# Twelve expert dots of the first token tile moved to GpSimd, their product pairs released by a count, picks and one-hot groups dealt out anew

## The diff under test

Twelve dots of the first tile, two in each of the units 2 to 7, go to GpSimd and ScalarE (`xg[:, 0]`, the tokens of the first tile, is scaled for it by ScalarE beforehand). VectorE is left with 144 of the 156 dots. A product of four pieces is now two halves; each waits for a semaphore that VectorE raises immediately ahead of one of its next two dots, and before it waited for a dot to be done. The plan counts a buffer with such products as held for 6 steps, before 4.5. Pick steps may now stand behind any VectorE dot: units 0 and 7 to 8 take more, units 2 and 9 fewer, and eleven steps leave the second tile. VectorE's eleven one-hot groups stand at even distances in units 9 to 11, and the late keys are turned one unit earlier. The diagonal's scratch buffer is doubled.

```diff
-DVE_GROUP_AT = {at: n for n, at in enumerate([(10, k) for k in (0, 1, 5, 6, 10, 11, 15)] + [(11, k) for k in (1, 5, 6, 10)])}
+DVE_GROUP_AT = {at: n for n, at in enumerate([(9, k) for k in (1, 5, 9, 14)] + [(10, k) for k in (1, 5, 9, 14)] + [(11, k) for k in (1, 5, 9)])}
...
-STEPS_BY_UNIT = {0: 13, 1: 16, 2: 20, 7: 18, 8: 8, 9: 16, 10: 0, 11: 0}
+STEPS_BY_UNIT = {0: 20, 1: 16, 2: 16, 8: 13, 9: 0, 10: 0, 11: 0}
 
 def on_pool(u, k):
-    return u >= PH and k in (2, 7, 12) and (u, k) not in ((8, 2), (11, 12))
+    if u < PH:
+        return 3 <= u < PH - 1 and k in (4, 11) or u == PH - 1 and k in (6, 11) or u == 2 and k in (5, 11)
+    return k in (2, 7, 12) and (u, k) not in ((8, 2), (11, 12))
...
-def quiet(u, k):
-    return on_pool(u, k) or on_pool(u, k - 1) or on_pool(u, k - 2)
+def next_dots(n):
+    return [m for m in range(n + 1, min(n + 6, len(EARLY))) if not on_pool(*EARLY[m]) and not on_pe(*EARLY[m])][:2]
...
+HALVES = [(n, half) for n in range(len(EARLY)) if on_pool(*EARLY[n]) for half in range(2)]
+HALF_AT = [next_dots(n)[half] for n, half in HALVES]
...
+FREE_AT = [n + (6 if on_pool(*EARLY[n]) else 3.5 if on_pe(*EARLY[n]) else 0) for n in range(len(EARLY))]
 def slot_order():
-    freed = sorted(range(len(EARLY)), key=lambda n: n + (4.5 if on_pool(*EARLY[n]) else 3.5 if on_pe(*EARLY[n]) else 0))
+    freed = sorted(range(len(EARLY)), key=lambda n: FREE_AT[n])
...
-        open_at = [k for k in range(PTOP) if (3 <= k < 10 if u == 0 else not quiet(u, k) and not on_pe(u, k)) and (u != 7 or k < 11) and (u != 8 or k > 9)]
+        open_at = [k for k in range(PTOP) if (u > 0 or k > 2) and not on_pe(u, k) and not on_pool(u, k)]
...
-        def products(n):
-            pool.wait_ge(u_in[SLOT[n]], u_count(n))
-            for c in range(NWIDE):
-                if c % 2 == 0:
-                    pool.wait_ge(dot_ok, dve_dots(*EARLY[n + 1 + c // 2]))
+        def products(n, half):
+            if half == 0:
+                pool.wait_ge(u_in[SLOT[n]], u_count(n))
+            pool.wait_ge(beside, HALVES.index((n, half)) + 1)
+            for c in range(2 * half, 2 * half + 2):
                 cols = u_ring[:, SLOT[n], WIDE * c:WIDE * c + WIDE]
-                last = nc.gpsimd.tensor_tensor(cols, cols, xg[:, 1, WIDE * c:WIDE * c + WIDE], ALU.mult)
-            last.then_inc(prod_ok, 1)
+                last = nc.gpsimd.tensor_tensor(cols, cols, xg[:, EARLY[n][0] // PH, WIDE * c:WIDE * c + WIDE], ALU.mult)
+            if half:
+                last.then_inc(prod_ok, 1)
...
+            freed = FREED[n - RING_U] if n >= RING_U else 0
+            while n >= N_FEW + RING and halves_done < len(HALVES) and HALF_AT[halves_done] <= FREE_AT[freed]:
+                if halves_done == 0:
+                    pool.wait_ge(xn2_ok, 2)
+                products(*HALVES[halves_done])
+                halves_done += 1
...
-                if on_pool(*EARLY[FREED[n - RING_U] - 1]):
-                    products(FREED[n - RING_U] - 1)
-                pool.wait_ge(dot_ok, dve_dots(*EARLY[FREED[n - RING_U]]))
+                pool.wait_ge(dot_ok, dve_dots(*EARLY[freed]))
...
+            if w == 9:
+                nc.scalar.activation(xg[:, 0], xg[:, 0], ACT.Copy, scale=stat[:, 3, 6:7]).then_inc(xn2_ok, 1)
...
-            if k in (6, 11) and on_pool(c, k - 4):
-                sum_of(c, k - 4)
+            if c >= PH and k in (6, 11) and on_pool(c, k - 4) or c < PH and k > 4 and k != PTOP and on_pool(c, k - 5):
+                sum_of(c, k - 4 if c >= PH else k - 5)
...
+            if PTOP * c + k in HALF_AT:
+                dve.sem_inc(beside, 1)
             if not on_pool(c, k) and not on_pe(c, k):
                 dot(c, k)
```

More of the change, by code:

```diff
@@ L144 @@
 N_FEW = 2 * PTOP
+HALVES = [(n, half) for n in range(len(EARLY)) if on_pool(*EARLY[n]) for half in range(2)]
+HALF_AT = [next_dots(n)[half] for n, half in HALVES]
+assert HALF_AT == sorted(set(HALF_AT))
+FREE_AT = [n + (6 if on_pool(*EARLY[n]) else 3.5 if on_pe(*EARLY[n]) else 0) for n in range(len(EARLY))]
 def slot_order():
-    freed = sorted(range(len(EARLY)), key=lambda n: n + (4.5 if on_pool(*EARLY[n]) else 3.5 if on_pe(*EARLY[n]) else 0))
+    freed = sorted(range(len(EARLY)), key=lambda n: FREE_AT[n])
     slots = []
@@ L268, in build @@
     rows_t = at("rows_t", 32, [P, 2, NK, P])
-    diag_st = at("diag_st", 48, [P, P])
+    diag_st = at("diag_st", 49, [P, 2, P])
     ident_r = at("ident_r", 48.5, [P, P])
@@ L434, in build @@
     prod_ok = sem("prod_ok")
+    beside = sem("beside")
     rt_pe = sem("rt_pe")
@@ L667, in gather @@
             return pool.indirect_dma_start(dst, None, table, bass.IndirectOffsetOnAxis(ap=idx_all[:, PTOP * unit + k:PTOP * unit + k + 1], axis=0))
-        def products(n):
-            pool.wait_ge(u_in[SLOT[n]], u_count(n))
-            for c in range(NWIDE):
-                if c % 2 == 0:
-                    pool.wait_ge(dot_ok, dve_dots(*EARLY[n + 1 + c // 2]))
+        def products(n, half):
[3 more added lines that the diff above has]
+            for c in range(2 * half, 2 * half + 2):
                 cols = u_ring[:, SLOT[n], WIDE * c:WIDE * c + WIDE]
-                last = nc.gpsimd.tensor_tensor(cols, cols, xg[:, 1, WIDE * c:WIDE * c + WIDE], ALU.mult)
-            last.then_inc(prod_ok, 1)
+                last = nc.gpsimd.tensor_tensor(cols, cols, xg[:, EARLY[n][0] // PH, WIDE * c:WIDE * c + WIDE], ALU.mult)
+            if half:
+                last.then_inc(prod_ok, 1)
+        halves_done = 0
         for n, (u, k) in enumerate(EARLY):
@@ L689, in _ @@
                 wait(pool, dot_ok, n - RING + 1)
[L690 to L693, removed]
-            else:
-                if on_pool(*EARLY[FREED[n - RING_U] - 1]):
-                    products(FREED[n - RING_U] - 1)
-                pool.wait_ge(dot_ok, dve_dots(*EARLY[FREED[n - RING_U]]))
+            elif on_pool(*EARLY[freed]):
+                pool.wait_ge(sum_dot, pool_dots(*EARLY[freed]))
+            elif on_pe(*EARLY[freed]):
+                pool.wait_ge(rt_pe, 4 * pe_dots(*EARLY[freed]))
+            else:
+                pool.wait_ge(dot_ok, dve_dots(*EARLY[freed]))
             gather(u_ring[:, SLOT[n]], u_tab, u, k).then_inc(u_in[SLOT[n]], 16)
-        for n in FREED[-RING_U:]:
-            if on_pool(*EARLY[n - 1]):
-                products(n - 1)
+        for n, half in HALVES[halves_done:]:
+            products(n, half)
         pool.wait_ge(prod_ok, pool_dots(N_EARLY, 0))
@@ L1091, in _ @@
             if k == 0:
-                if on_pool(c - 1, 12):
-                    sum_of(c - 1, 12)
+                for pk in (11, 12):
+                    if on_pool(c - 1, pk):
+                        sum_of(c - 1, pk)
                 if c == PH:
@@ L1110, in _ @@
                         scores_of(u + 1)
-            if (c, k) == (10, 0):
+            if (c, k) == (9, 0):
                 late_keys_turned()
@@ L1441, in diagonal @@
             dve.wait_ge(mix_pe, n + 1)
-            nc.vector.tensor_tensor_reduce(out=diag_st[:, :], in0=ident_r[:, :], in1=ps[:, 2 + n % 2, 0:P], scale=0.5, scalar=0.0,
+            nc.vector.tensor_tensor_reduce(out=diag_st[:, n % 2], in0=ident_r[:, :], in1=ps[:, 2 + n % 2, 0:P], scale=0.5, scalar=0.0,
                                            op0=ALU.mult, op1=ALU.add, accum_out=early_dots[:, u, k:k + 1]).then_inc(diag_ok, 1)
@@ L1919, in _ @@
         for at_dot in EARLY[PTOP * PH:]:
-            if at_dot == (10, 0):
+            if at_dot == (9, 0):
                 turn_late_keys()
```

## What the kernel has to compute

```python
q = (xt @ w_q).reshape(n, PEER_HEADS, 2, PEER_QDIM // 2)
s = jnp.einsum("nhpd,hpkd->nhpk", q, sub_keys)
s1, i1 = lax.top_k(s[:, :, 0], PEER_TOPK)
s2, i2 = lax.top_k(s[:, :, 1], PEER_TOPK)
cand_s = (s1[..., :, None] + s2[..., None, :]).reshape(n, PEER_HEADS, PEER_TOPK * PEER_TOPK)
...
top_s, pos = lax.top_k(cand_s, PEER_TOPK)
experts = jnp.take_along_axis(cand_i, pos, axis=-1)
g = jax.nn.softmax(top_s, axis=-1)
a = jax.nn.gelu(jnp.einsum("td,thkd->thk", xc, u_tab[ec]))
out = jnp.einsum("thk,thkd->td", gc * a, v_tab[ec])
```

## Baseline

| | |
|---|---|
| Profiled execution | 2049.88 us, span 2048.6 us |
| TensorE busy | 1809.2 us (88%), mean granted clock 0.938 |
| VectorE busy | 1535.7 us (75%) |
| ScalarE busy | 904.1 us (44%) |
| GpSimd busy | 538.3 us (26%) |
| DMA | 627.88 MB, mean 306 GB/s |
| First, last dot of the ring | start at 767.2 and 1293.7 us |
| First multiplication with `v_tab` | starts at 1323.1 us |

### Its profile

One profiled execution on the slowest core, in us unless ns is written; L12 is line 12 of the kernel. 1 busy time (PEld: TensorE's weight loads), 2 busy tenths in 40 slices (PEclk: granted clock), 3 DMA queues, 4 the chain that ended last, 5 costly groups with the idle time before them and its releaser, 6 DMA issues.

```text
span 2048.6 us, 28555 instructions
## 1 busy us (share of the span) xinstructions
PE 1809.2 (88%) x11068; PEld 1614.6 (79%) x11068; DVE 1535.7 (75%) x2027; ACT 904.1 (44%) x1449; POOL 538.3 (26%) x426
## 2 busy tenths in 40 slices
PE   6999999999999999957776344599999999999997
PEld 6999999999999887856775234488878888888886
DVE  5464444344465548999999999877888889999997
ACT  5444444444444441122322999733333343434443
POOL 0000000001044003433333577122121114445441
PEclk9999999999999999978888556799999999999999
DMA  9566556555466869999999999498999999999994
GB/s 318 158 170 175 159 166 173 170 162 172 143 186 221 313 246 419 380 423 388 392 384 379 391 392 386 178 345 344 397 401 383 395 369 388 400 405 401 397 400 190
DMA packets 293543, 627.88 MB, mean 306 GB/s; under 512 B 10364, under 2 KB 223405, under 8 KB 234958
## 3 DMA queue, kind: packets, MB, share of 16 engines
q0 software_dynamic: 48400, 343.95, 42.1%
q1 hardware_dynamic: 244558, 282.20, 40.3%
q10 hardware_dynamic: 496, 0.58, 0.1%
HBM read 622.45 MB, written 8.44 MB: 308 GB/s over the span
## 4 chain that ended last, share of the span: by engine, by line
PE 66%; DVE 20%; DVEq 6%; issue 4%; DMA 2%; ACT 1%; POOL 1%; SPq 0%; ACTq 0%; POOLq 0%
PE ps L1948 34%; PE ps L1610 23%; DVE u_ring L1435 10%; DVEq L1390 6%; PE ps L1790 4%; PE ps L1776 1%; DVE pick L1423 1%; PE ps L1715 1%; DMA v_raw<-in_peer_v 1%; PE ps L1696 1%; DVE ones_d L1471 1%; DMA raw<-in_w_in 1%; DVE ones_d L1465 1%; PE ps L1705 1%; DVE pick L1420 1%
## 5 line engine op out<-in xcount | busy, mean ns | idle before, releaser
L1198 DVE TENSOR_TENSOR w_lo<-raw,w_hi 128x2048 fp32r<-128x2048 f32 x112 | 259.1, 2313 | 325.7 <-ACT w_hi L729 325.6
L1610 PE MATMUL ps<-act_hi,w_hi 128*128 128x256 f32 x1536 | 440.3, 287 | 4.9 <-DVE act_lo L1323 2.9
L1610 PE MATMUL ps<-act_hi,w_lo 128*128 128x256 f32 x1536 | 434.6, 283 | 0.0
L1610 PE MATMUL ps<-act_lo,w_hi 128*128 128x256 f32 x1536 | 434.5, 283 | 0.0
L1133 ACT ACTIVATE v_hi<-v_raw 128x2048 fp32r<-128x2048 f32 x128 | 245.6, 1918 | 403.2 <-PE ps L1948 203.6
L1948 PE MATMUL ps<-v_hi,c_hi 128*128 128x512 f32 x1024 | 403.8, 394 | 2.8 <-DVE c_lo L1508 2.8
L1948 PE MATMUL ps<-v_hi,c_lo 128*128 128x512 f32 x1024 | 402.8, 393 | 0.0
L1948 PE MATMUL ps<-v_lo,c_hi 128*128 128x512 f32 x1024 | 401.3, 392 | 0.0
L1435 DVE CUSTOM_DVE_ANT_0 u_ring<-u_ring,ps 128x2048 f32<-128x2048 f32 x156 | 352.8, 2277 | 12.0 <-DMA u_ring<-in_peer_u,idx_all 11.7
L1504 DVE TENSOR_TENSOR v_lo<-v_raw,v_hi 128x2048 fp32r<-128x2048 f32 x128 | 293.1, 2290 | 68.6 <-ACT v_hi L1133 68.1
L729 ACT ACTIVATE w_hi<-raw 128x2048 fp32r<-128x2048 f32 x112 | 214.1, 1911 | 262.6 <-PE ps L1610 217.8
(11 more groups left out here) (244 smaller groups left out, 2185.1 us busy)
## 6 DMA issues: line engine op xcount, KB each, us to landing
v_raw<-in_peer_v SPq DMA_DIRECT2D x128, 1024.0 KB, 7.5
raw<-in_w_in SPq DMA_DIRECT2D x80, 1024.0 KB
raw<-in_w_out SPq DMA_DIRECT2D x16, 1024.0 KB
wq<-in_peer_w_q SPq DMA_DIRECT2D x8, 2048.0 KB, 12.5
raw<-in_w_br_a SPq DMA_DIRECT2D x16, 512.0 KB
bias_by_query<-bias_by_distance POOLq DMA_DIRECT2D x1, 4096.0 KB, 19.8
bias_st<-bias_by_query POOLq DMA_DIRECT2D x16, 256.0 KB, 4.7
raw<-in_w_br_b SPq DMA_DIRECT2D x16, 256.0 KB
```

Of the source, the lines that this page charges most:

```text
L1198: nc.vector.tensor_tensor(w_lo[:, j % NHL], raw[:, j % NRAW], w_hi[:, j % NHL].bitcast(F32), ALU.subtract).then_inc(lo_done, 1)
L1610: last = nc.tensor.matmul(out_ap, w_parts[wp][:, slot, k], act_parts[ap][:, k], start=(k == k0 and m == 0), stop=(k == k1 - 1 and m == 2))
```

## Expected

VectorE was taken to bound the gather-and-dot stage, DMA close behind and ScalarE as full in the second tile. Gains of 13 us (first tile) and 3 us (second) summed to 16 us: 2036 us, range 2025 to 2048.

## Measured

New time over old: 0.9982, so close to no change.

The changed kernel takes 2048.79 us (median of 20 runs, 2045.61 to 2056.32), the one before 2054.11 us in the same comparison; the ratio is 0.9982, with a 95% interval of 0.9974 to 0.9989. By the ratio that is a gain of 3.7 us, about a quarter of the 16 us forecast; the two medians lie 5.3 us apart. The profiled execution took 2052.38 us, span 2051.1 us. It reaches its first gather of the dots' stage 3.3 us later than the profiled execution of before.

A forecast was written before the change was run, and what follows sets the result against it.

The forecast's parts named there:

- 13 us from taking twelve dots from VectorE in the first tile: First tile: moving twelve dots of 2.28 us each off VectorE gains 13 us, under a ceiling of 18 us.
- 3 us in the second tile from moving picks out of it: Second tile: moving eleven pick steps out and spreading one-hot groups gains 3 us, since ScalarE is full there.
- 7 us less VectorE work: Second tile: moved pick steps and spread one-hot groups take about 7 us from VectorE, counted as 3 us.
- VectorE sets the pace: Gathers and dots, 767 to 1296 us: VectorE is busy 47.4 of 50 us, then 48 to 50 in the second tile.
- DMA's 427 GB/s as the ceiling: First tile: at 427 GB/s each gather falls from about 2.65 to 2.46 us, 96 of them by 18 us.
- longer-held buffers as the price: Gather ring: a slot with products is held about six steps, so fewer gathers are in flight.
- rival sentence: Late products overlap picks: half-microsecond stalls at 44 pairs (22 us) and a drained ring give about 2060 us; slower: 0.07.

## Review

### Why the prediction was wrong in size, though not in direction

The prediction summed three terms: 13 us from taking twelve dots from VectorE in the first tile, 3 us in the second tile from moving picks out of it, and nothing for where those picks went. It gave 2036 us (2025 to 2048); the kernel takes 2048.79 us, a ratio of 0.9982 (0.9974 to 0.9989), faster by 3.7 us by that ratio.

**The main cause: two costs in the first tile eat most of the relief.** They are 9.1 us for the redistribution, which moved pick steps into it, and 11.9 us for the products that GpSimd makes in VectorE's place, against 23.1 us of relief. From the first gather to the first product with `v_tab` the stage went from 562.9 to 558.4 us. Runs that took the change apart give the terms. With the twelve dots put back on VectorE and all else of the change kept, the stage took 569.4 us: the redistribution costs 9.1 us in the first tile (first gather to the turned picks) and gives 2.6 in the second. With the twelve dots moved as well, the first tile is 11.2 us shorter. With those dots cut to 128 of 2048 columns on VectorE instead, it was 23.1 us shorter. So the sum is +9.1 for the redistribution, -23.1 for the free relief, +11.9 for the price of the products, -2.4 for the second tile: -4.5 us. Against the 16 us forecast 11.5 are missing: 9.1 of them are the redistribution in the first tile, 1.8 the dots, 0.6 the second tile.

**The step that failed: the moved picks were booked once.** Eleven pick steps were counted as leaving the second tile (7 us less VectorE work, 3 us of it worth anything) and never as arriving in the first, where by the prediction's own reading VectorE sets the pace. The second tile gained little because ScalarE is full there, 48.5 to 49.7 us of 50; the first, where VectorE was busy 47.4 us of 50, paid 9.1 us. Of these, 5.9 are VectorE's added work (343.4 to 349.3 us busy) and 3.2 are idle time, 2.6 of it new waits for TensorE's diagonals. The run with the dots put back keeps every other part of the change, so the 9.1 us belong to the redistribution as a whole; that all of it comes from the eleven steps isn't shown. Work moved from a stage bound by another engine into a stage bound by this one is a loss.

**The twelve dots: 11.2 us where 13 was counted, but for another reason.** The prediction took DMA's 427 GB/s as the ceiling and longer-held buffers as the price. The ceiling is there: with the twelve dots nearly free, DMA moved 426 to 427 GB/s in every 50 us from 862 to 1112 us. The changed kernel stays below it, at 406 GB/s from 860 to 1130 us, and most of the price is another one: VectorE's small operations are stretched while GpSimd multiplies. With each product piece cut from 512 to 128 columns, buffers still held as long, the first tile took 360.7 us instead of 369.1. The pick and gelu operations of five kinds took 18.3 us instead of 30.0. The 11.7 us are half a microsecond for each of the first tile's 24 pairs; the prediction had this very price in its rival sentence and gave it no part in the sum. Held buffers and the rest account for the other 3.5 us. That the two numbers, 11.2 and 13, lie close is luck: the 11.2 us are won on a first tile that the redistribution had made 9.1 us longer, and against the kernel before, the first tile became 2.1 us shorter in all.

Nor is the stretch paid alike everywhere: half of it, 5.8 us, and 4.5 of the 8.4 us gained lie in the last of the first tile's units, while the two units before it take 41 us with long and with short products.

The size of a stretch could be read before the change, in the second tile, where GpSimd multiplied already. There, of two shift operations (0.22 us in the first tile), one took 4.49 us; it began beside a product of four pieces, which ended at 1165.62, and was itself done at 1165.65. Kernel before, VectorE and GpSimd:

```profile
1161.16 4.49 DVE L1417 TENSOR_SCALAR thl<-tp 128x16 uint32<-128x16 uint32 x1
...
1160.68 4.94 POOL L676 TENSOR_TENSOR u_ring<-u_ring,xg 128x512 f32<-128x512 f32 x4
```

**Why the count ahead of a dot doesn't prevent the collision.** In the traces a pair starts only when the gathers ahead of it in GpSimd's program are issued, even if VectorE has released it earlier. One such pair waited behind a gather. VectorE of the changed kernel (start, duration, operation):

```profile
1098.15 2.28 DVE L1455 CUSTOM_DVE_ANT_0 u_ring<-u_ring,ps 128x2048 f32<-128x2048 f32 x1
...
1101.52 0.69 DVE L1446 TENSOR_REDUCE key_all<-pick 128x32 f32<-128x512 f32 x1
1102.28 1.95 DVE L1448 SCALAR_TENSOR_TENSOR idx_all<-key_all 128x16 uint32<-128x16 f32 x1
1104.16 2.27 DVE L1455 CUSTOM_DVE_ANT_0 u_ring<-u_ring,ps 128x2048 f32<-128x2048 f32 x1
```

And GpSimd at the same time:

```profile
1100.72 0.95 POOL L678 DMA_INDIRECT u_ring<-in_peer_u,idx_all  x1 [3.25 <-PE ps L1875]
1101.68 2.51 POOL L687 TENSOR_TENSOR u_ring<-u_ring,xg 128x512 f32<-128x512 f32 x2
1104.35 0.98 POOL L678 DMA_INDIRECT u_ring<-in_peer_u,idx_all  x1 [0.16 <-issue]
```

The pair was released ahead of the dot at 1098.15. GpSimd stood in a gather that waited 3.25 us for TensorE to free a buffer, so the pair began at 1101.68, when the dot was over. The index operation behind the dot, 0.18 us elsewhere, took 1.95 us and ended at 1104.23, as the pair did at 1104.19. Going through the two timelines this way, 17 of the 24 pairs of the first tile begin 0.8 us or more after their dot's start, seven of them over 4 us, and a pair lasts 2.5 us against a dot's 2.3. The Trainium skill ("SBUF — State Buffer", section "Who interferes with whom") says that a VectorE operation contends with GpSimd when it runs in a two-port mode, or when it has two inputs in SBUF and GpSimd's operation reads SBUF; whichever comes second is blocked for the whole of the first one's instruction. The trace agrees on which operations are stretched: `tensor_scalar`, `tensor_tensor` and `scalar_tensor_tensor` are. In the case above VectorE waited out both pieces of the pair. The dot, whose second input is in PSUM, takes 2277 ns with 88 product pieces around as it did with 40, and the `tensor_reduce`, which that section says never contends on trn2, stays at 0.69 us.

**The second tile: 2.4 us where 3 was counted, and right in its reason.** The prediction cut 7 us of VectorE relief to 3, because ScalarE is full there. ScalarE waits for VectorE 0.2 us in it in the changed kernel, and its length is 188.8 to 189.4 us in five kernels that differ only in the first tile. With 15.7 us of ScalarE's work on the one-hot groups left out, the changed kernel gained only 2.3 us there and the kernel before 10.2. What stands behind ScalarE in the changed kernel is VectorE or DMA: VectorE's 44 one-hot operations take 26.7 us then, against 12.2 in the kernel before with the same cut, and it is busy 49.9 us of the 50 from 1200 us on, but DMA moves 426 GB/s there as well. The prediction had VectorE set the pace of the whole stage, as the chain of work that ended last has it, and ScalarE only just as full; the 10.2 us show that less ScalarE work shortens this tile before the change as well.

What stays open: how the 3.5 us divide between held buffers, the sums and later gathers (and, as they rest on one profile of each kernel, their exact size), what holds some units at 41 us, and whether the stretch can be avoided with full products. Dealing the picks only to dots with no pair beside them was tried and lost 15.2 us of stage (573.6 against 558.4): with the picks in bursts VectorE waited 23.2 us for TensorE's diagonals.

### What to carry to other kernels

When work moves between stages, price it where it arrives as well as where it leaves, by the engine that is full in each; here a redistribution that moved eleven small steps cost 9.1 us on the side where VectorE was the limit and gave 2.6 on the side where ScalarE was. A release that is early is not a start: if the helper engine runs in order, what it waits for ahead of the released work decides with what the work collides. And a busy engine whose instruction count has fallen is a sign to compare mean durations of its small operations, form by form, before believing that it has more to do.

### What was not expected of the hardware

A four-operation one-hot group of VectorE (4 times 128 x 128, `tensor_scalar`) takes 1.10 us undisturbed and 4.01 us with products of GpSimd beside it (both in the changed kernel with less ScalarE work); a 128 x 16 index operation takes 0.18 us and, beside a pair of products in the changed kernel, 1.95 us. In the profile this waiting is busy time of VectorE, not idle time: in the changed kernel's first tile from unit 2 on, 13.1 us of it are stretch (five kinds of small operations take 30.0 us, and 16.9 with the twelve dots put back). So the views of waits never name GpSimd as what VectorE waited for.
